# Tighter hand-overs around the sparse gather: last extraction passes moved ahead, eight early key gathers, attention units drawn together by four products, weight units loaded in halves

**Trace summary.** How to read it: one execution, slowest core, us unless ns; L and a number is a source line. 1 busy time by engine, 2 the same in 40 slices (tenths; PEclk the granted TensorE clock), 3 DMA queues, 4 the chain that set the end, 5 groups by cost and what they waited for, 6 DMA issues and landing times. The chain is left out here.

```text
span 1765.7 us, 26873 instructions
## 1 busy us (share of the span) xinstructions
PE 1686.6 (96%) x10109; PEld 969.1 (55%) x10109; DVE 1262.6 (72%) x2081; ACT 764.8 (43%) x1812; POOL 533.8 (30%) x632
## 2 busy tenths in 40 slices
PE   8989999999999999998999999999998979999999
PEld 6534434444446566665444544444434866777775
DVE  2399969999996799992795455545455777777772
ACT  2367867874225344432221342322212655545551
POOL 2502200100012111100226777777731512222320
PEclk9999999999999999999999999999999869999999
DMA  7406440110016112203313555655689444444321
GB/s 232 137 1 230 153 146 15 39 52 30 31 68 264 68 49 82 86 13 107 101 48 109 150 171 150 183 156 167 219 286 313 140 140 119 117 99 106 95 68 50
DMA packets 164024, 211.35 MB, mean 120 GB/s; under 512 B 45576, under 2 KB 114720, under 8 KB 163872
## 3 DMA queue, kind: packets, MB, share of 16 engines
q1 hardware_dynamic: 121912, 153.62, 26.7%
q0 software_dynamic: 16896, 50.35, 9.2%
q10 hardware_dynamic: 25088, 5.66, 1.6%
HBM read 165.86 MB, written 43.74 MB: 119 GB/s over the span
## 5 line engine op out<-in xcount | busy, mean ns | idle before, releaser
L1578 POOL DMA_INDIRECT scores<-in_cache_k,rowidx x128 | 135.3, 1057 | 41.2 <-issue 35.8
L2211 POOL DMA_INDIRECT home<-in_cache_v,rowidx x128 | 132.8, 1038 | 39.0 <-issue 38.4
L1189 DVE MAX8 top_v<-scores 128x8 f32<-128x4100 f32 x32 | 141.6, 4426 | 0.4
L1191 DVE FIND_INDEX8 top_i<-top_v,scores 128x8 uint32<-128x4100 f32 x32 | 141.5, 4423 | 0.0
L1193 DVE MATCH_REPLACE8 scores<-top_v,scores 128x4100 f32<-128x4100 f32 x32 | 141.2, 4413 | 0.0
L186 ACT ACTIVATE junk_topk_h<-key_mask,bs_cand 128x640 f32<-128x640 f32 (+1 forms) x104 | 102.0, 983 | 30.9 <-DVE bs_cand L196 25.8
L965 PE MATMUL acc<-w_out_att,xnT 128*128 128x512 f32 x256 | 112.7, 593 | 0.0
L1399 PE MATMUL ring<-w_out_att,ogT_blk 128*128 128x512 f32 x256 | 111.3, 593 | 1.0 <-ACT ogT_blk L1432 0.9
L965 PE MATMUL acc<-w_kvq,xnT 128*128 128x512 f32 x256 | 111.4, 593 | 0.0
L3600 PE MATMUL PY<-home,ogT_dn 128*128 128x512 f32 x224 | 101.7, 595 | 0.0
L2524 DVE SCALAR_TENSOR_TENSOR y_ch<-x_pad,conv_w,y_ch 128x1024 f32<-128x1024 f32 x72 | 92.5, 1285 | 2.6
(11 more groups left out here) (560 smaller groups left out, 3579.2 us busy)
## 6 DMA issues: line engine op xcount, KB each, us to landing
S_s<-in_dn_w_in SPq DMA_DIRECT2D x24, 512.0 KB, 4.8
qkv_d<-y_ch SPq DMA_DIRECT2D x24, 512.0 KB, 3.6
qkv_t<-qkv_d SPq DMA_DIRECT2D x8, 1536.0 KB, 8.0
home<-in_dn_w_in SPq DMA_DIRECT2D x5, 2048.0 KB, 14.1
x<-in_x_all SPq DMA_DIRECT2D x8, 512.0 KB, 4.8
w_kvq<-in_att_w_in SPq DMA_DIRECT2D x2, 2048.0 KB, 13.2
qT_d<-qTb SPq DMA_DIRECT2D x8, 512.0 KB, 2.7
gate_d<-sgate SPq DMA_DIRECT2D x8, 512.0 KB, 3.1
```

The lines of the kernel that those rows point to most:

```text
L1189: link(dve.max(v, scores[:]))
L1191: dve.max_index(top_i[:, 8 * r:8 * r + 8], v, scores[:])
L1578: pool.indirect_dma_start(rows[:, j % KR, c, :], None, ck, bass.IndirectOffsetOnAxis(ap=idx[:, c, query(j):query(j) + 1], axis=0)).then_in ...
L2211: pool.indirect_dma_start(vg[:, j % VR, c, :], None, cv, bass.IndirectOffsetOnAxis(ap=rowidx[:, c, query(j):query(j) + 1], axis=0)).then_i ...
```

**Old kernel.**

| | before |
|---|---|
| median of three runs | 1768.22 us |
| profiled execution, its own time | 1767.48 us |
| span of the profile | 1765.7 us |
| TensorE matmul busy | 1686.6 us (96%) |
| VectorE busy | 1262.6 us (72%) |
| ScalarE busy | 764.8 us (43%) |
| GpSimd busy | 533.8 us (30%) |
| mean granted TensorE clock | 0.977 |

**Reference program.**

```python
def _att_sample(q, k, v, iq, iw, ik, cache_k, cache_v, cache_idx_k, page_table, layer):
    ...
    idx, valid = _indexer_topk(iq, iw, ik_all, q_pos, min(TOPK_MAX, (past + T) // 4))
    in_past = idx < past
    pidx = jnp.minimum(idx, past - 1)
    phys = jax.vmap(lambda pt, pg: pt[pg])(page_table, pidx // PAGE_SIZE)
    off = pidx % PAGE_SIZE
    ...
        old = cache[phys, off][:, :, :, layer]
    ...
    return _sparse_attend(q, select(cache_k, k), select(cache_v, v), valid)

def _dn_branch(xn, S0, conv_buf, w_in, conv_w, A_log, dt_bias, o_gain, w_out):
    B, T, _ = xn.shape
    qkv, z, b, a = _split(xn @ w_in, (CONV_DIM, DN_WIDTH, DN_HEADS, DN_HEADS))
    qkv, new_buf = _short_conv(qkv, conv_buf, conv_w)
    ...
```

**Change tried.** The last three extraction passes go to the end of `prompt_attend`, ahead of the last residual. In `dn_inputs` the page table is loaded earlier, the merge and the page lookup move up by a pair, the row numbers are turned in pair two (into another PSUM bank), eight keys instead of four are gathered there, and VectorE instead of GpSimd applies the last gain. In `conv_attend` `LAST` falls from `POINTS - 1` to `POINTS - 5`, and the first two weight units of `dn_sample` are loaded in four halves, each as soon as its space is free.

```diff
@@ -1530,6 +1530,7 @@
                 ahead += span(hc)
             normed(NH - 2)
             normed(NH - 1)
+            between(dve, NX_B, NX)
             residual(NB - 1)
 
 
@@ -1559,7 +1560,7 @@
         return self.at[key] + 1
 
 
-KR, EARLY_KEYS = 8, 4
+KR, EARLY_KEYS = 8, 8
 
 
 def query(j):
@@ -1579,7 +1580,7 @@
                                 bass.IndirectOffsetOnAxis(ap=idx[:, c, query(j):query(j) + 1], axis=0)).then_inc(env["kg_in"][j % KR], 16)
 
 
-def dn_inputs(nc, env, between):
+def dn_inputs(nc, env):
 
     d, keep = env["dram"], env["keep"]
     ident, xT = keep["ident"], keep["xT"]
@@ -1617,7 +1618,7 @@
         mm_done, th_ok, gz_ok, ba_ok = sem("dmm_done"), sem("dth_ok"), sem("dgz_ok"), sem("dba_ok")
         ba_done, baT_ok, ba_nat = sem("ba_done"), sem("baT_ok"), sem("ba_nat")
         phys_ok, row_t, row_ok = sem("phys_ok"), sem("sel_row_t"), env["row_ok"]
-        turned_rows = acc[:, 3, 0:2 * NS]
+        turned_rows = acc_ch[:, 0, 0:2 * NS]
         prod, sa_ok, sb_ok, t_ok, p1_ok, p5_ok, u1_ok, u2_ok, c22_ok, c12_ok, c21_ok = (
             sem("dz_" + k) for k in ("prod", "sa_ok", "sb_ok", "t_ok", "p1_ok", "p5_ok", "u1_ok", "u2_ok", "c22_ok", "c12_ok", "c21_ok"))
         st = [env["stores"][f"z_out{u}"] for u in range(2)]
@@ -1676,13 +1677,13 @@
                 sp.dma_start(d["z_d"][rows(n), :], gz[:, n % 2, :]).then_inc(st[n % 2], 16)
             next_load(3)
             next_load(4)
-            store(0)
-            next_load(5)
             sp.dma_start(sel["off"], d["c_parity"]).then_inc(sel_in, 16)
             for b in range(DB):
                 for u in range(2):
                     sp.dma_start(sel["pti"][u * NS + b * DS:u * NS + (b + 1) * DS, :],
                                  d["page_table"][b:b + 1, u * NPG // 2:(u + 1) * NPG // 2].partition_broadcast(DS)).then_inc(sel_in, 16)
+            store(0)
+            next_load(5)
             next_load(6)
             store(1)
             next_load(7)
@@ -1719,11 +1720,16 @@
             gain(1)
             for n in range(5, NB):
                 rms(n)
-            for n in range(2, NB):
-                gain(n)
+            gain(2)
+            gain(3)
             pool.wait_ge(row_ok, 1)
-            for j in range(EARLY_KEYS):
+            for j in range(EARLY_KEYS // 2):
                 gather_keys_of(pool, env, j)
+            gain(4)
+            gain(5)
+            for j in range(EARLY_KEYS // 2, EARLY_KEYS):
+                gather_keys_of(pool, env, j)
+            gain(6)
 
         @block.tensor
         def _(pe):
@@ -1746,6 +1752,13 @@
                 for k in range(4):
                     ins = pe.matmul(dst, left[:, k, :], right[:, k, :], start=(first and k == 0), stop=(last and k == 3), skip_group_check=True)
                 ins.then_inc(prod, 1)
+
+            def turn_rows():
+                pe.wait_ge(tp_evac, 2 * NB)
+                pe.wait_ge(phys_ok, 1)
+                for c in range(2):
+                    ins = pe.transpose(turned_rows[:, c * NS:(c + 1) * NS], sel["phys"][:, c * P:(c + 1) * P], ident[0:NS, 0:NS])
+                ins.then_inc(row_t, 1)
 
             turn(0)
             turn(1)
@@ -1774,13 +1787,11 @@
                 product(bank(p, 1), S3, T3, False, True)
                 pe.wait_ge(p5_ok, p)
                 product(bank(p, 2), S4, b22, False, True)
+                if p == 2:
+                    turn_rows()
                 pe.wait_ge(th_ok, 4 * p + 1)
                 product(bank(p, 0), tokens(n + 1, half2), T4, True, True)
             pe.wait_ge(c21_ok, 2)
-            pe.wait_ge(phys_ok, 1)
-            for c in range(2):
-                ins = pe.transpose(turned_rows[:, c * NS:(c + 1) * NS], sel["phys"][:, c * P:(c + 1) * P], ident[0:NS, 0:NS])
-            ins.then_inc(row_t, 1)
             pe.wait_ge(wz_in[2], 16)
             for k in range(KT):
                 for j in range(4):
@@ -1788,6 +1799,7 @@
                                     start=(k == 0), stop=(k == KT - 1))
             ins.then_inc(ba_done, 1)
             pe.wait_ge(w_in[0], 16)
+            pe.wait_ge(row_ok, 1)
             for s in range(2):
                 if s == 1:
                     pe.wait_ge(baT_ok, 1)
@@ -1949,18 +1961,15 @@
                 dve.wait_ge(prod, made(p, 6))
                 dve.tensor_tensor(th[:, 1, 0:512], u2, bank(p, 0), ALU.subtract).then_inc(c21_ok, 1)
 
-            def rounds(a, e):
-                between(dve, NX_B + a, NX_B + e)
-
             norm(2)
             inputs()
             norm(3)
-            rounds(0, 1)
+            merged()
+            sums_a(1)
             norm(4)
-            sums_a(1)
             norm(5)
             sums_b(1)
-            rounds(1, 2)
+            page_hits(keep, sel, dve, link, 0)
 
             def row_numbers():
                 phys, phys2 = sel["phys"], sel["phys2"].rearrange("p (u k) -> p u k", u=2)
@@ -1975,25 +1984,26 @@
                 if p == 1:
                     norm(6)
                     norm(7)
-                    rounds(2, 3)
+                    page_sums(keep, sel, dve, link, 0)
                 elif p == 2:
-                    page_hits(keep, sel, dve, link, 0)
-                else:
                     page_sums(keep, sel, dve, link, 1)
                     row_numbers()
                 part2(p)
                 out12(p)
                 if p == 2:
-                    page_sums(keep, sel, dve, link, 0)
+                    dve.wait_ge(row_t, 1)
+                    dve.tensor_copy(keep["rowidx"][:].bitcast(U32), turned_rows).then_inc(row_ok, 1)
                 out21(p)
                 if p + 1 < PAIRS:
                     sums_b(p + 1)
                 if p == 1:
-                    merged()
-                elif p == 2:
                     page_hits(keep, sel, dve, link, 1)
-            dve.wait_ge(row_t, 1)
-            dve.tensor_copy(keep["rowidx"][:].bitcast(U32), turned_rows).then_inc(row_ok, 1)
+            n = NB - 1
+            dve.wait_ge(th_ok, gated(n))
+            dve.wait_ge(st[n % 2], 16 * (n // 2))
+            dve.wait_ge(gz_ok, n)
+            dve.tensor_tensor(gz[:, n % 2, :].rearrange("p (h e) -> p h e", h=H), th[:, n % 2, :].rearrange("p (h e) -> p h e", h=H),
+                              go[:].unsqueeze(1).broadcast_to([P, H, HD]), ALU.mult).then_inc(gz_ok, 1)
             x11, x12, x22 = xT[:, half1, 0:512], xT[:, half1, 512:1024], xT[:, half2, 512:1024]
             t1, t2 = keep["w_out_s"][:, half1, :], keep["w_out_s"][:, half2, :]
             link(dve.tensor_tensor(t1, x12, x11, ALU.subtract))
@@ -2041,7 +2051,7 @@
     PRODUCTS = 7
     POINTS = 4 + PRODUCTS * (PAIRS - 1)
     FIRST = 3
-    LAST = POINTS - 1
+    LAST = POINTS - 5
     HEADS_AT, MASKS_AT = 1, 5
     GATES_AT = 2
 
@@ -2172,11 +2182,17 @@
             def store(c):
                 sp.wait_ge(silu_ok, c + 1)
                 sp.dma_start(d["qkv_d"][c][:, P:], y[:, c % YR, :]).then_inc(st[c % YR], 16)
+            def unit_half(ready, a, half):
+                sp.wait_ge(v_read, ready)
+                sp.dma_start(ws[:, a, half, :], wv[:, half, a * 512:(a + 1) * 512]).then_inc(ws_in[a], 16)
             for i in range(1, PAIRS):
                 if i + 1 < PAIRS:
                     load(2 * i + 2)
                     load(2 * i + 3)
                 else:
+                    unit_half(QUADS - 2, 0, half2)
+                    unit_half(QUADS - 1, 1, half1)
+                    unit_half(QUADS, 0, half1)
                     sp.wait_ge(prod, made(i, 2))
                     sp.dma_start(wo[0], d["att_w_out"].rearrange("l (h p) n -> p (l h) n", p=P)[:, :, 0:512]).then_inc(wo_in[0], 16)
                 store(2 * i - 2)
@@ -2186,9 +2202,7 @@
                     sp.dma_start(keep["y_t0"][:], d["x_all"][0:P, :]).then_inc(xs_in, 16)
                     sp.wait_ge(dot_done, QUADS)
                     sp.dma_start(wo[1], d["att_w_out"].rearrange("l (h p) n -> p (l h) n", p=P)[:, :, 512:1024]).then_inc(wo_in[1], 16)
-            sp.wait_ge(v_read, QUADS)
-            for a in range(2):
-                sp.dma_start(ws[:, a, :, :], d["dn_w_in"].rearrange("l (k p) n -> p (l k) n", p=P)[:, :, a * 512:(a + 1) * 512]).then_inc(ws_in[a], 16)
+                    sp.dma_start(ws[:, 1, half2, :], wv[:, half2, 512:1024]).then_inc(ws_in[1], 16)
             sp.wait_ge(prod, made(PAIRS - 1, 6))
             sp.dma_start(keep["w_more_s"], wv[:, :, 1024:1536]).then_inc(env["stores"]["ws_in2"], 16)
             store(NCH - 2)
@@ -2210,13 +2224,11 @@
                 for c in range(2):
                     pool.indirect_dma_start(vg[:, j % VR, c, :], None, cv,
                                             bass.IndirectOffsetOnAxis(ap=rowidx[:, c, query(j):query(j) + 1], axis=0)).then_inc(v_in[j // STRIPS % (VR // STRIPS)], 16)
+            pool.memset(qpad[:], 0.0).then_inc(pad_ok, 1)
+            pool.memset(ppad[:], 0.0).then_inc(pad_ok, 1)
```

(8 more changed lines are left out.)

**After the run.** Run time stayed within half a per cent, up by 0.5%.

| | before | after |
|---|---|---|
| median | 1769.48 us (19 runs) | 1777.42 us (19 runs) |
| lowest to highest | 1763.54 to 1775.98 us | 1772.32 to 1790.32 us |
| ratio, 95% interval | | 1.005 (1.0036 to 1.0064) |
| profiled execution, its own time | 1767.48 us | 1790.32 us |

The profiled execution of the changed kernel is the slowest of its 19; its last stage, the scan, took 407.7 us at a lower granted TensorE clock (0.91 in the mean, against 0.94 to 0.96), against 395 to 397.2 us in every other profile of this study, so that stage is left out of what follows.

The account below looks back on a forecast made before the run. The prediction took TensorE, busy 96% of the span, to bound the kernel nearly everywhere. Its terms, -1 for the extraction passes, +12 for new waiting and -6 for the halves, gave +5 us: 1773 us, range 1761 to 1784.

Parts of the forecast that it names:

- The early gathers don't start the stream sooner: Channel tiles stage: the ninth key's gather still waits for the first key's turning, so GpSimd's stream ends where it did.
- Twelve microseconds of loss in that stage: Channel tiles stage: last weighing planned for about 1284, values not landed before about 1296; 12 us of new waiting.
- Minus one for the three extraction passes moved into VectorE's idle time: Ahead of the second stage: three passes of 4.4 us move into VectorE's waiting time, worth a microsecond at most.
- Minus six for loading the first two weight units in halves: Sample's projection: 4 MB leave the crowded transfer time, against a 3.78 us weight wait and 8.87 us units; 6 us gained.
- The strongest way to the other side: Gather stream starts sooner and isn't the limit; only the 6 us and part of the idle remain, about 1757 us.

**Why the prediction was right in time and wrong in one of its terms.**

**The main cause.** The kernel became slower because drawing the attention's units together by four products asked for keys and values sooner than GpSimd's gather stream could bring them. With the old length put back alone, in the changed kernel, the time fell from 1777.42 to 1763.85 us; with the units drawn together alone, in the kernel before, it rose from 1768.78 to 1781.76 us. The stage of channel tiles, in which the gathers run, took 362.5 us before, 374.1 us after, and 362.4 and 375.2 us in these two.

**The early gathers don't start the stream sooner: right, but the ninth key isn't the place that counts.** The ring of keys has eight places. With eight keys gathered ahead, the ninth finds the ring full until TensorE has turned the first key, and that happens at the same point of the schedule: GpSimd waited 14.28 us for it and went on 16.6 us into the stage, against 17.0 us before. The prediction read the gathers from there on as back to back. There is one more stop, at the nineteenth key, which needs the place of the eleventh; before and after:

```profile
1000.50 0.94 POOL L1578 DMA_INDIRECT scores<-in_cache_k,rowidx  x1 [1.64 <-PE tpk L2250]
```

```profile
1001.70 0.94 POOL L1579 DMA_INDIRECT scores<-in_cache_k,rowidx  x1 [0.83 <-PE tpk L2262]
```

That is 45.4 and 45.3 us into the stage, and 44.6 to 46.2 us in every kernel measured here. From there 220 gathers follow with 0.30 us between them and 1.02 us each in the mean, 290.4 us until 1292 us. Before, the same 220 took 293.5 us, as each was a little longer (1.03 us), so the stream ended 3.2 us sooner in the stage and not, as forecast, where it did.

**Twelve microseconds of loss in that stage: right in size, not quite in kind.** The prediction planned the last weighing four products (4 x 3.6 us) sooner and let it wait 12 us for its values. The stage grew by 11.6 us. Only 7.7 us of it are waits for keys, in four pieces of 2.37, 0.26, 2.90 and 2.20 us. The other 3.9 us appear as slower matmuls: the four groups of channel products took 280.4 us against 278.1 us, the key turnings 38.4 against 37.6 us, one group of dot products 9.4 against 8.6 us. The wait falls on keys, not on the values at the last weighing, at which the prediction looked: the attention units follow each other on TensorE, and what it lost at the keys it no longer had to lose at the values. Where a key is late, the profile's gather row is long over: the last key's second gather started at 1236.37 and ended on GpSimd at 1237.39, and TensorE waited until 1242.29.

The Trainium skill says of such rows, under "Perfetto Trace Analysis", section "DMA Instruction — SWDGE (GPSIMD)", that the profiled end of a GpSimd DMA is the end of descriptor generation, not of the data movement; the 4.9 us between that end and the turning agree with it.

The landing of the data is part of the wait. By the trace's landing times the keys of the three longer waits (the 45th, 57th and 64th) landed 5.03, 5.35 and 4.86 us after their rows on GpSimd had ended; the median of the key gathers with a recorded landing is 1.84 us. Each time SyncE had just issued two loads of 512 KB, the weights of a later pair of channel tiles, and the DMA share was 1.13 to 1.15 in the last 2 us of the wait. From SyncE's queue, the loads beside the second and the third of them:

```profile
1199.60 1.01 SPq L2171 DMA_DIRECT2D S_s<-in_dn_w_in  x2
...
1236.25 1.01 SPq L2171 DMA_DIRECT2D S_s<-in_dn_w_in  x2
```

Late landings of this size (up to 4.97 us) were there before the change, too, when every key was ready with time to spare. GpSimd's pace should account for the larger part: without the three earlier waits TensorE would have asked for the last key some 5.5 us sooner, at about 1234.6; its gather left GpSimd at 1237.4, and with the median landing TensorE would still have waited some 4.7 us. That is an estimate from these rows, which leaves everything else where it was. No run moved the loads, so their share isn't shown.

**Minus one for the three extraction passes moved into VectorE's idle time: right in size.** The stage of gate projections took 129.1 us against 130.3 us. VectorE's three passes ended at 821.8 us, and it still waited 2.88 us for the output product, so they did not hold it up. The microsecond lies at the stage's end, where TensorE's idle time ahead of the channel tiles fell from 1.65 to 0.32 us; that the moved passes alone brought it isn't shown.

**Minus six for loading the first two weight units in halves: wrong.** The sample's stage multiplies six weight units of 2 MB, one after the other. The step read the 3.78 us wait and the 8.87 us of the first two units in that stage as the price of the first two units' weights, and gave no working for the 6 us. The stage went from 47.4 to 47.1 us: 0.3 us, not 6 us. The first two units had their weights before, too, and ran just as long with halves (8.81 us); both times the granted clock was low there, 0.67 from 1320 to 1330 us before and 0.83 from 1330 to 1340 us after. The wait is for the fourth unit, whose load is issued only when the first unit has been used, behind 2 MB of gate weights, as the timeline of SyncE's queue in the changed kernel shows:

```profile
1286.47 12.74 SPq L2187 DMA_DIRECT2D home<-in_dn_w_in  x3
...
1334.00 0.39 SPq L2801 DMA_DIRECT2D w_z_s<-in_dn_w_in  x1
...
1340.61 6.96 SPq L2798 DMA_DIRECT2D home<-in_dn_w_in  x2
```

Taking 4 MB out ahead of the stage hardly helped transfers that start inside it: from the issue of the fourth unit's load to its use 13.4 us passed, against 14.1 us before, and between 1340 and 1370 us the DMA engines moved 354 to 387 GB/s, as against 363 to 387 GB/s between 1320 and 1360 us before. With the two units loaded whole again in the changed kernel, the stage took 50.1 us; so the halves are worth 3 us there, but only against a hole in the transfers that the same change had opened. (The whole units' loads stood in SyncE's queue behind a load that waits for a product of the channel tiles, and the DMA share fell to 0.06 for 10 us.)

**The sum.** The forecast was -1 + 12 - 6 = +5 us and 1773 us; the stages give -1.1 + 11.6 - 0.3 = +10.2 us in the profiles (before rounding, the first is 129.14 against 130.27), the medians +7.9 us (1777.42 against 1769.48). The time lies in the range, 4.4 us above the forecast, on the side of the term that failed; 1.3 us of the 4.4 us are the kernel before itself, which came out at 1769.48 instead of 1768.22 us. That the medians rose by 2.3 us less than the stages is not explained, and without it the forecast would have been further off: so far its closeness is luck. Of the chances, 0.53 stood on a change of at most 0.5%, and the ratio of 1.005 lies on that border.

**The strongest way to the other side** was that the early gathers let the stream start sooner. They don't: with the units drawn together but four early keys only, the ninth key's gather started 17.5 us into the stage, against 16.6 us with eight, and the stage took 375.2 us, against 374.1 us.

**What stays open.** Turning the first key alone one point earlier started the stream 3.6 us sooner, but GpSimd then waited 1.63, 1.07 and 2.56 us for the places of the tenth, eighteenth and nineteenth key, and at the nineteenth 0.7 us were left. The stage was 2.6 us shorter and the whole kernel 1.6 us, which is within its noise. What moving the later releases forward, or the loads of the channel tiles away from the waited-for keys, would bring was not run. Whether the rest of the change, at the old length, is a gain is not settled either: ratio 0.9976, interval 0.995 to 1.0002.

**What to carry to other kernels.**

A producer that runs back to back behind a ring was bound here by the last release that it had to wait for (the eleventh key's, not the first's), and by its own pace from there. Filling the ring earlier bought nothing beyond its size, and neither did moving the first release alone: look for the last stop in the producer's timeline, and at its pace behind it, before drawing the consumer together. Look also at when the data lands: the three keys that were waited for longest were late by some 3 us, beside other loads. And before loads are moved ahead, look which load the wait names, and when it was issued; a load that was issued inside the stage was hardly helped by those ahead of it.

**What the runs showed of the hardware that was not expected.**

Short waits cost clock as well as their own time, but not each of them. In the changed kernel's stage of channel tiles TensorE's granted clock was full (1.00) until 1205 us. It fell at the end of the wait of 2.90 us (1206.56), and again right behind the one of 2.20 us that ended at 1242.29. Windows of that kernel (busy time of TensorE, its weight loads, VectorE, ScalarE and GpSimd, granted clock, DMA share, GB/s):

```profile
1145.00:1155.00 10.00, 10.00 (x28) 4.65 (x27) 2.07 (x3) 3.57 (x5) 7.76 (x8) 1.00 0.51 155
1205.00:1215.00 10.00, 8.44 (x50) 3.97 (x51) 3.36 (x3) 0.75 (x2) 7.56 (x9) 0.83 0.46 135
1235.00:1245.00 10.00, 7.80 (x23) 3.64 (x22) 9.25 (x10) 1.36 (x4) 7.82 (x8) 0.93 0.74 206
1245.00:1255.00 10.00, 10.00 (x50) 4.19 (x49) 2.69 (x6) 3.08 (x4) 7.56 (x9) 0.90 0.58 188
```

```profile
1207.61 1.94 PE L2279 MATMUL lgp<-home,q_padded 128*32 128x256 f32 x16
...
1242.78 5.29 PE L2351 MATMUL acc_ch<-xnT,S_s 128*128 128x512 f32 x8
```

The means of 0.83, 0.93 and 0.90 are mixes of the two levels, 1.2 and 2.4 GHz. Behind the wait of 2.90 us four turnings took 1.11 us, where four took 0.60 us at 1199.40, and a group of dot products 1.94 instead of 1.07 us; behind the one of 2.20 us a group of eight matmuls of a product took 5.29 instead of 3.70 us. That is 3.0 of the 3.9 us of slower matmuls; the rest isn't traced. After the similar wait of 2.37 us that ended at 1141.95 the clock stayed at 1.00. With the slower matmuls counted above, 7.7 us of waits became 11.6 us of stage.
